# A folded router in column tiles, an output projection by halves, strided gather weights, and slot weights as part and rest

## What was changed

- The gain and bias of layer 1 are multiplied into the router's weights; sums over the columns (`rterm`) stand for mean and bias. The router works on the residual sum itself, in four column tiles of TensorE, and a matmul with `pick` adds the four and turns the result to rows. Mean and scale of each row are applied to the logits.
- The output projection of the second tile is split into halves, with the turning of finished halves between.
- ScalarE normalises. The rows to be gathered are normalised ones without gain and bias; these are applied to the gathered columns (`gx`). They are rounded in plain order, and the gather reads its weights at a stride of four elements.
- GpSimd writes the scaled residual `acc` directly, after the dispatch.
- The weights of a pair go to their slots as a rounded part and a rest, in four columns of one matmul.

```diff
-        rw = sb("rw", [P, KC, NG + NE])
+        rw = sb("rw", [P, KC, 32])
...
             for t in range(TB):
-                pe.wait_ge(s_h1Ta, t + 2)
-                if t:
-                    pe.wait_ge(s_h1Td, 1)
-                for k in range(KC):
-                    last = pe.matmul(bank[0:NG + NE, 4 + t, 0:P], rw[:, k, :], hT[:, k, t * P:(t + 1) * P],
-                                     start=(k == 0), stop=(k == KC - 1))
-                last.then_inc(s_rtT, 1)
...
+            def turn_half(t, half):
+                pe.wait_ge(s_y1, 2 * t + half + 1)
+                for k in range(4 * half, 4 * half + 4):
+                    last = pe.transpose(bank[:, 2 * t + half, k % 4 * P:(k % 4 + 1) * P],
+                                        work[:, t, k * P:(k + 1) * P], ident[:, :])
+                last.then_inc(s_yT, 1)
+
+            def route(t, half):
+                pe.wait_ge(s_yTo, 2 * t + half + 1)
+                for q in range(4):
+                    k = 4 * half + q
+                    last = pe.matmul(bank[32 * q:32 * q + 32, 4 + t, 0:P], rw[:, k, :], yT[:, k, t * P:(t + 1) * P],
+                                     start=(half == 0), stop=(half == 1))
+                if half:
+                    last.then_inc(s_rp, 1)
+
+            for c in range(4, KC):
+                for j in range(2):
+                    out_part(c, 0, j)
+            for c in range(4, KC):
+                out_part(c, 1, 0)
+            pe.wait_ge(s_mixp, KC)
+            turn_half(0, 0)
+            turn_half(0, 1)
+            for c in range(4, KC):
+                out_part(c, 1, 1)
+            turn_half(1, 0)
+            route(0, 0)
+            route(0, 1)
+            turn_half(1, 1)
+            stay_warm(7, 3)
+            route(1, 0)
+            route(1, 1)
+            stay_warm(7, 3)
             for t in range(TB):
-                for c in range(4, KC):
-                    out_part(c, t)
-
-            turn_rows(s_z1, 2, s_zT)
...
+                pe.wait_ge(s_rpo, t + 1)
+                last = pe.matmul(bank[:, 6, 32 * t:32 * t + NG + NE], lgp[:, t, :], pick[:, :], start=True, stop=True)
             last.then_inc(s_rt, 1)
-            stay_warm(7, 24)
+            stay_warm(7, 22)
...
+            stay_warm(6, 10)
...
-                                             part[:, t, k * P:(k + 1) * P],
+                                             by_rows(part, t)[:, k // 4, k % 4, :],
...
-            pe.wait_ge(s_h1hi, TB)
-            pe.wait_ge(s_h1lo, TB)
-            gather(0)
-            gather(1)
+            for step in range(TB * 2):
+                t, part = divmod(step, 2)
+                pe.wait_ge((s_h1hi, s_h1lo)[part], t + 1)
+                for k in range(4):
...
-                                last = pe.matmul(bank[:, 7, TB * P:TB * P + 2],
-                                                 own[:, t].rearrange("p e s -> p (e s)"),
-                                                 wcur[:, t, :], start=(t == 0), stop=(t == TB - 1))
+                                last = pe.matmul(bank[:, 7, TB * P:TB * P + 4],
+                                                 disp[:, t, 2 * (j % 2):2 * (j % 2) + 2, :].rearrange("p e s -> p (e s)"),
+                                                 wcur[:, t].rearrange("p i e -> p (i e)"),
+                                                 start=(t == 0), stop=(t == TB - 1))
...
+            link(dve.tensor_tensor(rb1, rw1, b1, ALU.mult))
+            link(dve.tensor_tensor(rw1, rw1, g1, ALU.mult))
+            dve.tensor_reduce(rsum[:, 0, :], rw1.rearrange("p k n -> p n k"), AX.X, ALU.add)
+            link(dve.tensor_reduce(rsum[:, 1, :], rb1.rearrange("p k n -> p n k"), AX.X, ALU.add))
...
+                link(dve.scalar_tensor_tensor(out=lgq[:, t, :], in0=rterm[:, 0, :], scalar=mv[:, t, 5:6],
+                                              in1=rterm[:, 1, :], op0=ALU.mult, op1=ALU.add))
...
             for t in range(TB):
-                dve.wait_ge(s_rtT, t + 1)
-                dve.tensor_copy(lgT[0:NG + NE, t * P:(t + 1) * P], bank[0:NG + NE, 4 + t, 0:P]).then_inc(s_rtTo, 1)
...
-            layer1_rest(0)
-            dve.wait_ge(s_rt, 1)
+                link(dve.scalar_tensor_tensor(out=lg[:, t, :], in0=bank[:, 6, 32 * t:32 * t + NG + NE],
+                                              scalar=mv[:, t, 4:5], in1=lgq[:, t, :], op0=ALU.mult, op1=ALU.add))
...
-            layer1_rest(1)
+            layer1_rest(0)
             dve.wait_ge(s_rank, 1)
...
             link(pass_ranks(0))
             dispatch(0)
+            layer1_rest(1)
...
+            pool.wait_ge(s_lnA, 1)
+            pool.wait_ge(m_wcur, 2)
+            pool.wait_ge(m_xgd, 2)
             for t in range(TB):
-                pool.wait_ge(s_zT, 2 * t + 2)
-                affine(t, work, ln1p, s_h1)
...
+                pool.wait_ge(s_z1, t + 1)
+                affine(t, acc, ln1p, s_acc)
```

More of the change, by code:

```diff
@@ L161, in hybrid_trunk_kernel @@
         rbias = sb("rbias", [P, NG + NE])
-        rw = sb("rw", [P, KC, NG + NE])
+        rw = sb("rw", [P, KC, 32])
+        pick = sb("pick", [P, NG + NE])
+        spare = sb("spare", [P, 1])
+        rsum = sb("rsum", [P, 2, NG + NE])
+        rterm = sb("rterm", [P, 2, NG + NE])
+        gx = sb("gx", [P, 2, KC])
         poolw = sb("poolw", [P, 2, DH])
@@ L194, in hybrid_trunk_kernel @@
         mv = sb("mv", [P, TB, 6])
-        lgT = early(2, [T])
+        lgq = early(2, [TB, NG + NE])
         lg = early(2, [TB, NG + NE])
@@ L202, in hybrid_trunk_kernel @@
         rankp = early(2, [PASSES * GROUPS + 1, TB, 4])
+        yT = xg
+        lgp = early(2, [TB, P])
         wpair = early(2, [PASSES * PAIRS + 1, TB, 2])
-        wcur = early(2, [TB, 2])
+        wcur_at = place[2]
+        early(2, [TB, 4])
+        wcur = rounded[RING][:, wcur_at:wcur_at + TB * 4].rearrange("p (t i e) -> p t i e", t=TB, i=2)
         wslot = early(2, [1])
@@ L228, in hybrid_trunk_kernel, with by_rows @@
         h1hi = rounded[RING + 2][:, TB * D:2 * TB * D].rearrange("p (t n) -> p t n", t=TB)
[L230 to L236, removed]
+        def by_rows(part, t):
+            return part[:, t, :].rearrange("p (j q i) -> p j i q", i=4, q=P)
         npass_f = sb("npass_f", [P, 8])
@@ L318, in hybrid_trunk_kernel @@
         s_o = sem("output_projected")
-        s_y1 = sem("residual_added")
-        s_z1 = sem("layer1_normalised")
[L321 to L327, removed]
+        s_rsum = sem("router_columns_summed")
+        s_rones = sem("router_sums_spread_in_psum")
+        s_rterm = sem("router_terms_ready")
+        s_y1 = sem("residual_half_added")
+        s_yT = sem("residual_half_turned")
+        s_yTo = sem("residual_half_turned_out")
+        s_nmr = sem("layer1_scale_and_shift_ready")
+        s_rp = sem("router_part_sums_in_psum")
+        s_rpo = sem("router_part_sums_out_of_psum")
+        s_rt = sem("router_logits_in_psum")
+        s_z1 = sem("layer1_normalised")
+        s_acc = sem("scaled_layer1_output_ready")
+        s_lnA = sem("layer1_params_scaled")
         s_re = sem("router_exp_argument")
@@ L336, in hybrid_trunk_kernel @@
         s_h1lo = sem("layer1_output_rest_rounded")
-        m_zero = sem("first_merge_operands_cleared")
         m_disp = sem("dispatch_ready")
@@ L521, in _ @@
                         load_pairs(sp.snap(again * 2 + half), half, 0)
-            sp.wait_ge(s_h1, TB)
+            sp.wait_ge(s_acc, TB)
             sp.dma_start(ln1p[:, 0, :], a["ln2_g"][0].partition_broadcast(P)).then_inc(s_lnp, 16)
@@ L540, in link @@
                 pool.wait_ge(s_pch, n[0])
+            pool.memset(rw[:, :, NG + NE:32], 0.0)
             link(pool.memset(ident[:, :], 0.0))
@@ L581, in _ @@
                 .then_inc(s_small, 16)
+            for i, name in enumerate(("ln1_g", "ln1_b")):
+                pool.dma_start(gx[:, i, :].rearrange("p (h i) -> p h i", h=2),
+                               a[name][0].rearrange("(h p i) -> p h i", p=P, i=4)).then_inc(s_small, 16)
             pool.wait_ge(s_lnp, 32)
@@ L599, in _ @@
                                        rounded[ROUNDED_AT[name]][:, c], ALU.subtract).then_inc(s_wlo[name], 1)
-            pool.wait_ge(s_lnp, 64)
-            for t in range(TB):
-                pool.wait_ge(s_zT, 2 * t + 2)
-                affine(t, work, ln1p, s_h1)
-            pool.wait_ge(m_disp, 1)
-            pool.memset(comb[:, 1, :].bitcast(F32), 0.0).then_inc(m_zero, 1)
-            pool.memset(moe_r[:, moe_at[0] - 2 * D:moe_at[0]].bitcast(F32), 0.0).then_inc(m_ylo, 2)
+            pool.wait_ge(m_disp, 1)
+            pool.memset(comb[:, 1, :].bitcast(F32), 0.0).then_inc(m_acc, 2)
+            pool.memset(moe_r[:, moe_at[0] - 2 * D:moe_at[0]].bitcast(F32), 0.0).then_inc(m_ylo, 2)
+            pool.wait_ge(s_lnA, 1)
+            pool.wait_ge(m_wcur, 2)
+            pool.wait_ge(m_xgd, 2)
+            for t in range(TB):
+                pool.wait_ge(s_z1, t + 1)
```

(182 more changed lines are left out.)

## What the kernel has to compute

```python
mixed = jnp.sum(g * up, axis=2) @ w_out[l]
h = layer_norm(DEEPNORM_ALPHA * h + mixed, ln1_g[l], ln1_b[l])
moe = hier_moe(h, router_g[l], router_g_b[l], router_e[l], router_e_b[l],
               expert_w_gate[l], expert_w_up[l], expert_w_down[l])
h = layer_norm(DEEPNORM_ALPHA * h + moe, ln2_g[l], ln2_b[l])

def hier_moe(x, rg, rg_b, re, re_b, wg, wu, wd):
    t = x.reshape(-1, D)
    pg = jax.nn.softmax(t @ rg + rg_b)           # 4 groups, the best one is taken
    pg_top, g_idx = lax.top_k(pg, 1)
    le = (t @ re + re_b).reshape(-1, 4, 4)       # 16 experts, two of the group are taken
    le = jnp.take_along_axis(le, g_idx[:, :, None], axis=1)[:, 0]
    pe_top, e_idx = lax.top_k(jax.nn.softmax(le), 2)
    gate = pg_top * pe_top / jnp.sum(pe_top, axis=-1, keepdims=True)
    ...
    for e in range(16):
        h = jax.nn.silu(t @ wg[e]) * (t @ wu[e])      # 1024 -> 512
        out = out + combine[:, e:e + 1] * (h @ wd[e])
```

## The kernel as it stood

| what | value |
|---|---|
| median of 3 runs | 483.28 us (481.81 to 483.67) |
| the profiled execution's own time | 484.37 us |
| its span in the profile | 482.6 us |
| TensorE busy | 453.7 us (94%) |
| VectorE, ScalarE, GpSimd busy | 251.5, 162.9, 57.2 us |
| loads from 270 to 450 us | 420 to 423 GB/s |
| granted TensorE clock, 240 to 270 us | 0.89 of full speed |
| granted TensorE clock, 270 to 300 us | 1.00 |
| TensorE busy from 240 to 270 us | 25.46 of 30 us |

### One profiled run, no edit

One profiled execution on the slowest core, in us unless ns is written; L12 is line 12 of the kernel. 1 busy time (PEld: TensorE's weight loads), 2 busy tenths in 40 slices (PEclk: granted clock), 3 DMA queues, 4 the chain that ended last, 5 costly groups with the idle time before them and its releaser, 6 DMA issues.

```text
span 482.6 us, 6937 instructions
## 1 busy us (share of the span) xinstructions
PE 453.7 (94%) x2795; PEld 314.8 (65%) x2795; DVE 251.5 (52%) x508; ACT 162.9 (34%) x259; POOL 57.2 (12%) x63
## 2 busy tenths in 40 slices
PE   7999999999999999999769999999999999999880
PEld 6789999999999999988644334543444435443330
DVE  5069759988978668895581222222211313122247
ACT  4076475456564794530742000100022101101020
POOL 8845900000000000000810000000000000000000
PEclk9899999999999999999879999999999999999995
DMA  8991544543544458999806999999999999999912
GB/s 258 286 366 51 175 149 154 193 140 99 177 145 172 173 176 295 418 414 358 346 0 236 424 420 419 422 422 418 422 422 423 420 422 420 422 424 422 418 71 87
DMA packets 39147, 140.89 MB, mean 292 GB/s; under 512 B 6680, under 2 KB 10929, under 8 KB 26832
## 3 DMA queue, kind: packets, MB, share of 16 engines
q1 hardware_dynamic: 37856, 138.72, 73.6%
q10 hardware_dynamic: 752, 1.58, 0.9%
q0 software_dynamic: 512, 0.22, 0.3%
HBM read 139.46 MB, written 1.05 MB: 291 GB/s over the span
## 4 chain that ended last, share of the span: by engine, by line
PE 81%; DMA 8%; DVE 5%; SPq 5%; issue 1%; ACT 0%; DVEq 0%
PE bank L1074 19%; PE bank L1320 17%; PE bank L1345 10%; PE bank L984 6%; DMA ring<-in_expert_w_down_dram 6%; SPq L452 4%; PE bank L1211 4%; PE bank L955 4%; PE bank L1260 4%; PE bank L1199 4%; PE bank L1270 3%; DMA ring<-in_w_in_dram 2%; PE bank L1191 1%; PE bank L997 1%; PE bank L1009 1%; PE bank L1234 1%
## 5 line engine op out<-in xcount | busy, mean ns | idle before, releaser
L1320 PE MATMUL bank<-ring,gates 128*64 128x512 f32 x512 | 114.5, 599 | 2.5 <-DMA ring<-in_expert_w_up_dram 2.5
L1074 PE MATMUL bank<-rounded 128*128 128x256 f32 x768 | 95.0, 284 | 0.0
L1074 PEld LDWEIGHTS bank<-rounded 128*128 128x128 f32 x768 | 92.8, 192 | 0.8 <-issue 0.7
L1320 PEld LDWEIGHTS bank<-ring,gates 128*64 128x64 f32 x512 | 36.1, 138 | 72.1 <-issue 67.7
L1345 PE MATMUL bank<-ring,gates 128*64 128x512 f32 x256 | 57.8, 597 | 0.1
L1860 DVE SCALAR_TENSOR_TENSOR gates<-gates,bank 128x512 f32<-128x512 f32 x8 | 6.0, 748 | 78.5 <-PE bank L1320 78.5
L1493 DVE TENSOR_TENSOR rounded<-ring,rounded 128x1024 fp32r<-128x1024 f32 x32 | 37.0, 1218 | 11.1 <-ACT rounded L707 11.1
L1345 PEld LDWEIGHTS bank<-ring,gates 128*64 128x64 f32 x256 | 17.2, 136 | 33.6 <-issue 29.9
L1871 DVE TENSOR_TENSOR rounded<-bank,rounded 128x512 fp32r<-128x512 f32 x16 | 11.1, 691 | 52.1 <-ACT rounded L897 40.7
L707 ACT ACTIVATE rounded<-ring 128x1024 fp32r<-128x1024 f32 x32 | 31.2, 1056 | 4.2 <-PE bank L984 4.1
L984 PE MATMUL bank<-rounded 128*128 128x256 f32 x240 | 29.6, 284 | 0.0
(11 more groups left out here) (255 smaller groups left out, 549.6 us busy)
## 6 DMA issues: line engine op xcount, KB each, us to landing
ring<-in_expert_w_gate_dram SPq DMA_DIRECT2D x32, 1024.0 KB, 16.7
ring<-in_expert_w_up_dram SPq DMA_DIRECT2D x32, 1024.0 KB, 19.8
ring<-in_expert_w_down_dram SPq DMA_DIRECT2D x32, 1024.0 KB, 19.6
ring<-in_w_in_dram SPq DMA_DIRECT2D x10, 2048.0 KB, 7.8
ring<-in_w_branch_dram SPq DMA_DIRECT2D x2, 2048.0 KB, 8.2
ring<-in_w_out_dram SPq DMA_DIRECT2D x2, 2048.0 KB, 10.4
ring<-in_w_in_dram SPq DMA_DIRECT2D x3, 1024.0 KB, 14.2
ring<-in_w_in_dram SPq DMA_DIRECT2D x1, 1280.0 KB, 9.0
```

Source lines behind the costliest of these rows:

```text
L1074: last = pe.matmul(bank[:, b, c * T:(c + 1) * T], w[wpart][:, k, at:at + P], hT_part[hpart][:, k, :], start=(k == 0 and hpart == wpart), s ...
L1320: last = pe.matmul(bank[CAP * e:CAP * e + CAP, part // 2, :], xg[:, FC * h + k, c:c + CAP], w[:, e, k * HALF:(k + 1) * HALF], start=(h == ...
```

## Timing with the edit

The kernel now needs 0.69% more time.

| kernel | median of its runs | lowest to highest | ratio to before (95% interval) |
|---|---|---|---|
| before | 481.4 us, 20 runs | 480.48 to 483.67 | |
| after | 484.56 us, 20 runs | 483.15 to 488.13 | 1.0069 (1.0051 to 1.0088) |

The changed kernel is 0.7% slower. Five of its 20 runs took 487.4 to 488.1 us at a mean granted clock of 0.973, where the shortest had 0.985, and no trace shows in which stage that clock was low.

A forecast was written before the change was run, and what follows sets the result against it. Expert-loop loads and matmuls, taken as nearly level, were to move with the router stage before them. Logits 6.1 us earlier, with gather and first-part changes, summed to 7.3 to 8.4 us earlier: 475.5 us, range 472.5 to 479.5.

The forecast's parts named there:

- the sum of the likeliest case: Router stage to first expert part: logits 6.1 us earlier, first part ending 247.4 to 248.5; in all 7.3 to 8.4 us earlier.
- the strongest way to slower: Expert loop: weights at a stride of four load at half pace, adding 17 us less 2.5 of slack; slower 0.06.
- Loads and matmuls of the loop are nearly level, so both move with the stage: Expert loop: 40 loads at about 421 GB/s, TensorE waiting only 2.5 us late; both move by what the router stage loses.
- The router stage gives 7.3 to 8.4 us: Between output projection and expert loop: logits at 234.7, gather ending near 242.7, first part from 243.9; 7.3 to 8.4 us earlier.
- Strided reads, if slow, double the gather: 17 us, and about 490 us: Expert loop: each 2.18 us gather doubles, eight add 17 us less 2.5 of slack, about 490 us; slower 0.06.
- Slot weights as part and rest save a fraction of a microsecond a pair, little of it visible: Expert loop: a fraction of a microsecond of TensorE time saved per pair, little of it visible under the loads.
- Column sums fall into VectorE's 4.80 us wait: Convolution stage: the column sums added to VectorE fall into its 4.80 us wait.
- Applying gain and bias on GpSimd has over 10 us: Expert loop: the affine on GpSimd has over 10 us before the first merge needs it.

## Looking back

### Why the prediction was wrong

The forecast was 475.5 us, faster; measured were 484.56 us against 481.4, slower by 0.7%. The forecast counted from 483.28 us, the median of three runs; over twenty runs before took 481.4, so this starting point did not cause the miss. The step that failed is the sum of the likeliest case: it put no cost on the gather's new weight reads, at a stride of four float32 elements, and kept them only as the strongest way to slower, with a chance of 0.06. They measured 14.7 us of TensorE's time in the loop, and 11.7 us of the median.

**The main cause of the measured outcome is that the strided weight reads in the expert loop cost more than the rest of the change gains: by the medians, 11.7 us against 8.6.** With a stride of two in place of four, the changed kernel took 472.83 us: 11.7 us less than with the stride of four, and 8.6 us less than the kernel before. Two more kernels agree: with the contiguous gather put back alone the changed kernel took 476.61 us, 8 us less, and with the strided gather alone the kernel before took 491.71 us, 10.3 us more. On the chain of work that ended last each of eight gathers takes 3.94 us in place of 2.10, 14.7 us in all; the loop grew by 9.6 us, and the router stage ahead of it became 8.6 us shorter. The two traces so leave about 1 us of loss where the medians show 3.2; the other 2 us are not placed by any trace.

The steps, one by one:

- *Loads and matmuls of the loop are nearly level, so both move with the stage.* Right as long as TensorE's time in the loop stays, and that is why the stride hit. Before, TensorE waited 2.5 us for loads in the last stretch, so that little extra work could hide; with 14.7 us more the waits vanished, and the loop went from 210.3 us (held by loads) to 219.9 us (held by TensorE). With a stride of two or contiguous weights it is 209.8 and 209.9 us again, and TensorE waits 3.6 and 3.4 us for loads.
- *The router stage gives 7.3 to 8.4 us.* Right in its sum, in part by luck. The first weight slot is given back 10.6 us earlier (245.17 us in place of 255.80), but the trace of before was 2.1 us behind ahead of this stage: VectorE starts the first half of the residual sum at 222.07 us there and at 220.00 in the changed kernel. From that start to the first slot before needed 33.7 us and the changed kernel 25.2, so 8.6 us are the stage's. With the 2.1 us added, the logits were ready at 233.2 us (forecast 234.7), the first gather ended at 242.9 (forecast 242.7), and the first expert part started at 243.6 (forecast 243.9): the logits came 1.5 us early, and the way from them to the end of the gather took 9.7 us in place of 8.0. About 1 us of the 8.6 is that the first expert part ran at the full granted clock in the trace of the changed kernel (3.65 us) and partly at the low one before (4.64). How much each piece of the new router gave was not separated. One reading was off, without harm: 227.51 us is the start of the first residual half of the second tile; the last half started at 228.97.
- *Strided reads, if slow, double the gather: 17 us, and about 490 us.* The mechanism was right and the price near: 3.94 us on the chain is 1.88 times 2.10, 14.7 us and not 17. The 490 came out too high by that, by a starting point 1.9 us above the median of twenty runs, and by the 1.8 us of the part-and-rest slot weights, which count as soon as TensorE holds the loop.
- *Slot weights as part and rest save a fraction of a microsecond a pair, little of it visible.* Right: 0.22 us a pair, and with a cheap gather the loop, held by the loads, is only 0.4 to 0.5 us shorter than before.
- *Column sums fall into VectorE's 4.80 us wait.* Right: they and the building of `pick` behind them end at 156.05 us, and 3.07 us of waiting still follow.
- *Applying gain and bias on GpSimd has over 10 us.* Right, but with little to spare. It started only at 250.38 us, behind the copies of the second gather, and ended at 259.92; the first add to its output came at 260.67 us, 10.3 us after the start.

What the profile before could have said: there the 16 matmuls of a gather take 2.18 us, and for 1.97 of these the weight loads are busy too, so a slower load has little to hide behind. The weight loads of the second gather in before, then in the changed kernel:

```profile
255.73 1.97 PEld L1260 LDWEIGHTS bank<-rounded 128*128 128x128 f32 x16 [0.81 <-issue]
245.10 3.81 PEld L1321 LDWEIGHTS bank<-rounded 128*128 128x128 f32 x16 [0.81 <-issue]
```

Loads and matmuls both became 1.84 us longer, and eight gathers against a few microseconds of waiting leave little to absorb it. The chance of 0.06 was not worked out from a row, since no row shown of before has a rounded weight tile read at a stride.

On the read itself: contiguous 2.17 us, stride of two 2.19 us, stride of four 4.02 us for 16 loads and matmuls. A stride of four float32 elements puts every element 16 bytes from the one before; a stride of two leaves two in each 16 bytes. The Trainium skill, page "SBUF — State Buffer", section "Specifications (TRN2)", says that its memory has lines of 16 bytes, that at least two hits in a line are needed for full bandwidth, and that each step to a new line is paid for. By that rule the runs agree: two hits in a line cost nothing visible, one hit a line 1.84 to 1.85 us in a gather of 16. Only these three layouts were tried.

### What to carry to other kernels

When a rearrangement is moved from a copy that happens once to a weight read that happens in a loop, price the read by the number of times it is done, and ask what the engine waits for there: here 0.8 us less of rounding a tile on VectorE and 1.0 us on ScalarE was paid with 14.7 us of TensorE. A layout between the two gave the lowest median of the three (472.83 us; contiguous 476.61, with ranges that overlap): pairs of neighbours kept together cost the copies little (2 x 0.68 us for a tile on VectorE, against 2.04 for the full turn and 1.22 for none) and the weight load nothing that shows. Where two limits are level, a change that shortens what stands ahead of both is only safe if it adds to neither. And before two traces are compared by their times from the start, check that they stand level ahead of the change: here one was 2.1 us behind.

### What the runs showed of the hardware

- Sixteen weight loads of 128 rounded float32 columns in a row came every 238 ns with every element in a new 16 bytes (3.81/16), every 124 ns with two elements in 16 bytes, and every 123 ns contiguous. The matmuls of 256 columns behind them did not hide the difference (4.02, 2.19 and 2.17 us).
- The first gather ran at the low of the two clock levels, 1.2 GHz, in most of its stretch in all three variants of the changed kernel: the granted clock from 236 to 240 us was 0.57, 0.50 and 0.57 of full speed (stride of four, contiguous, stride of two), after TensorE had been busy for 2.75 of 4 us from 232 to 236. There the stride of four cost less: 4.04 us at a granted clock of 0.67 over the gather, against 3.40 for the stride of two at 0.59 and 3.78 contiguous at 0.50. At the full clock it is 4.02 against 2.19 and 2.17 us: the gather at a stride of four took as long below the full clock as at it.
- In the trace with the contiguous gather the low clock lasted into the first expert part (5.60 us in place of 3.65), which with the slower rounding (2.02 against 2 x 0.68 us for the subtraction) makes its first slot come free at 247.65 us, 2.5 us later than with a stride of two.
